# The sample rows' output tile, multiplied into the two partition halves of one bank

**Profile.** How to read it: one execution, slowest core, us unless ns; L and a number is a source line. 1 busy time by engine, 2 the same in 40 slices (tenths; PEclk the granted TensorE clock), 3 DMA queues, 4 the chain that set the end, 5 groups by cost and what they waited for, 6 DMA issues and landing times.

```text
span 337.4 us, 5521 instructions; the slowest of 8 cores (332.9 to 337.4 us)
## 1 busy us (share of the span) xinstructions
PE 289.6 (86%) x1723; PEld 148.2 (44%) x1723; DVE 191.1 (57%) x355; ACT 114.4 (34%) x207; POOL 111.5 (33%) x164
## 2 busy tenths in 40 slices
PE   0345739999999999999999999999999999998840
PEld 0222314444444444444455454446555558764420
DVE  0351015445573554287878839478746657476881
ACT  2511014207452234313543156524224523321330
POOL 7493055213523531042326342313322131241210
PEclk9999958999999999999999999999999999999995
DMA  6999999999998984349335725115560012346223
GB/s 160 210 157 173 162 164 151 160 190 255 208 207 151 174 158 82 100 82 315 121 96 153 191 90 158 54 62 80 172 187 2 31 64 69 119 99 184 99 87 126
DMA packets 22992, 46.47 MB, mean 138 GB/s; under 512 B 10930, under 2 KB 11314, under 8 KB 21940
## 3 DMA queue, kind: packets, MB, share of 16 engines
q0 software_dynamic: 6624, 21.24, 35.5%
q1 hardware_dynamic: 16340, 24.89, 26.0%
HBM read 50.76 MB, written 8.85 MB: 177 GB/s over the span
## 4 chain that ended last, share of the span: by engine, by line
PE 59%; DMA 25%; DVE 5%; issue 4%; POOL 3%; DVEq 1%; ACT 1%; SPq 1%; POOLq 0%; ACTq 0%
PE pb L489 36%; PE pb L720 14%; DMA win_bf<-win_l 12%; DMA wada<-wada_l 10%; PE pb L608 7%; DMA xa<-x_s 2%; DVE ob L818 1%; PE pb L672 1%; POOL xa L317 1%; DMA hT<-xn 1%; DVE ob L736 1%; DVE ob L737 1%; DVE tmp L682 0%; PE pb L415 0%; POOL wh L355 0%
## 5 line engine op out<-in xcount | busy, mean ns | idle before, releaser
L489 PE MATMUL pb<-hT,win_bf 128*128 128x512 bf16 (+3 forms) x680 | 126.0, 342 | 1.6 <-DMA win_bf<-win_l 1.3
L489 PEld LDWEIGHTS pb<-hT,win_bf 128*128 128x128 bf16 x680 | 66.0, 98 | 57.9 <-issue 2.8
L720 PE MATMUL pb<-wout_bf,yT 128*128 128x512 bf16 (+1 forms) x256 | 58.1, 379 | 2.8 <-DVE tmp L663 1.3
L489 PE MATMUL pb<-hT,wh 128*128 128x512 bf16 (+3 forms) x280 | 55.9, 363 | 2.8 <-DVE hT L435 2.8
L565 POOL TENSOR_TENSOR yT<-tmp,tmp 128x512 bf16<-128x512 f32 (+3 forms) x20 | 23.3, 1164 | 61.4 <-DVE tmp L560 32.3
L489 PEld LDWEIGHTS pb<-hT,wh 128*128 128x128 bf16 x280 | 28.2, 101 | 29.3 <-issue 9.8
L546 DVE SCALAR_TENSOR_TENSOR tmp<-spad,pv,tmp 128x512 f32<-128x512 f32 (+2 forms) x40 | 27.0, 674 | 21.0 <-ACT tmp L537 13.8
L692 POOL TENSOR_TENSOR yT<-tmp,tmp 128x512 bf16<-128x512 f32 (+3 forms) x20 | 22.0, 1099 | 49.8 <-DVE tmp L682 24.7
L720 PEld LDWEIGHTS pb<-wout_bf,yT 128*128 128x128 bf16 (+1 forms) x256 | 23.9, 98 | 30.6 <-issue 3.7
L749 ACT ACTIVATE junk<-ob 128x1024 bf16<-128x1024 f32 (+1 forms) x16 | 16.9, 1053 | 40.3 <-DVE ob L739 40.3
L608 PE MATMUL pb<-wv_bf,hT 128*128 128x512 bf16 (+1 forms) x136 | 30.3, 379 | 0.0
(11 more groups left out here) (96 smaller groups left out, 255.0 us busy)
## 6 DMA issues: line engine op xcount, KB each, us to landing
y_p<-ob SPq DMA_DIRECT2D x15, 512.0 KB, 2.8
xc<-x_p SPq DMA_DIRECT2D x14, 512.0 KB, 6.5
wada<-wada_l POOLq DMA_DIRECT2D x6, 1024.0 KB, 34.7
xa<-x_p POOLq DMA_DIRECT2D x10, 512.0 KB, 38.4
win_bf<-win_l POOLq DMA_DIRECT2D x17, 256.0 KB, 41.7
xa<-x_p SPq DMA_DIRECT2D x8, 512.0 KB, 6.6
wout_bf<-wout_l POOLq DMA_DIRECT2D x2, 1024.0 KB, 59.4
wh<-winh_l POOLq DMA_DIRECT2D x4, 256.0 KB, 26.6
```

The lines of the kernel that those rows point to most:

```text
L489: ii = pe.matmul(bk.t[:, 0:B.N], lhsT=wsl(m, k), rhs=hT[B.h][:, k, 0:B.N], start=(k == 0), stop=(k == 7))
L720: ii = pe.matmul(bk.t[R, :], lhsT=yT[B.y][:, k, ti * 128:ti * 128 + P], rhs=wout_bf[:, n, k, :], start=(k == 0), stop=(k == 7))
```

**Old kernel.**

| what | value |
|---|---|
| time, median of 3 runs | 337.69 us |
| lowest of 3 runs | 336.74 us |
| the profiled execution, slowest core: its span | 337.4 us |
| spans of the eight cores | 332.9 to 337.4 us |
| PE busy | 289.6 us (86%) |
| DVE busy | 191.1 us (57%) |
| ACT busy, POOL busy | 114.4 us (34%), 111.5 us (33%) |

**Computes.**

```python
def mixer_layer(x, c, ...):                      # x: (B, T, 1024)
    shift, scale, gate = split(silu(c) @ w_ada + b_ada)
    h = rms_norm(x, g_norm) * (1 + scale) + shift
    h_a, b_a, c_a, z_a, u_b, v_b, z_b = split(h @ w_in)      # 7 x 512 columns
    y_a = b_a * dwconv3(c_a * h_a) * silu(z_a)
    v_n = layer_norm(v_b, g_v, b_v)
    y_b = u_b * chunk_spatial_mix(v_n, w_s, b_s) * silu(z_b)
    y = concatenate([y_a, y_b]) @ w_out                      # (B, T, 1024)
    return x + gate * y, new_buf, v_n
# both groups: y_out = rms_norm(x + gate * y, g_final)
# prompt: 8 x 2048 rows; sample: 128 sequences x 4 rows, each with its own gate
```

**Change tried.** For the sample tile the two column halves of the output projection go into the two partition halves of one bank: columns 0 to 511 of the 64 rows into partitions 0 to 63, columns 512 to 1023 into partitions 64 to 127. The input rows, the gate and the closing work follow that layout, so C_s1 and C_sq act on 128 partitions and 512 columns. Each half's sum of squares is sent to the other partition half by a transfer of one value per partition, and C_s2 adds the two. C_s3 scales and stores each half by itself. So that the gate comes out in this layout, the stationary operand of gate_ada is 192 columns wide (sample, prompt, sample), and each half takes 128 of them. The scale and offset of v get other places in memory.

```diff
     def C_mm(B, i, k0, k1):
         ti, P, kind = B.tiles[i]
+        if kind == "s":
+            bk = nbank()
+            cst[(B.i, i)].append(bk)
+
+            def fs(pe):
+                for k in range(8):
+                    for n in range(2):
+                        ii = pe.matmul(bk.t[64 * n:64 * n + 64, :], lhsT=yT[B.y][:, k, ti * 128:ti * 128 + P],
+                                       rhs=wout_bf[:, n, k, :], start=(k == 0), stop=(k == 7))
+                return ii
+            op("pe", fs, r=[("yT", B.y, k) for k in range(8)] + [("wout", 0), ("wout", 1)], w=[bk.res])
+            return
...
     def C_s1(B, i, sq=True):
+        if kind == "s":
+            (xt, xr), xr1, bk = cst[(B.i, i)]
...
+            op("dve", lambda e: e.tensor_tensor(out=o[:, 0:512], in0=bk.t[:, :], in1=gate_s[:, 0:512], op=ALU.mult),
+               r=[bk.res, ("gate_s", 0), ("gate_s", 1)], w=[ores])
+            op("dve", lambda e: e.tensor_tensor(out=o[:, 0:512], in0=o[:, 0:512], in1=xt[:, 0:512], op=ALU.add),
+               r=[ores, xr, xr1], w=[ores])
...
     def C_sq(B, i):
+        if kind == "s":
+            op("act", lambda e: e.activation(out=junk[:, 0:512], in_=o[:, 0:512], func=AF.Square,
+                                             accum_out=st[:, 0:1]), r=[ores], w=[sres, "junk"])
+            for h in range(2):
+                op("sp", lambda e, h=h: e.dma_start(out=st[64 * h:64 * h + 64, 2:3],
+                                                    in_=st[64 - 64 * h:128 - 64 * h, 0:1]),
+                   r=[sres], w=[("ssx", h)], dma=True)
+            return
...
     def C_s2(B, i):
+        if kind == "s":
+            op("dve", lambda e: e.tensor_tensor(out=ss, in0=ss, in1=st[:, 2:3], op=ALU.add),
+               r=[sres, ("ssx", 0), ("ssx", 1)], w=[sres])
...
     def C_s3(B, i):
+        if kind == "s":
+            def fn(e):
+                for n in range(2):
+                    H = slice(64 * n, 64 * n + 64)
+                    ii = e.scalar_tensor_tensor(out=o[H, 0:512], in0=o[H, 0:512], scalar=st[H, 1:2],
+                                                in1=gf_bc[H, 512 * n:512 * n + 512], op0=ALU.mult, op1=ALU.mult)
+                return ii
+            op("dve", fn, r=[ores, sres, "gf_bc"], w=[ores])
+            for n in range(2):
+                store(y_s[:, 512 * n:512 * n + 512], o[64 * n:64 * n + 64, 0:512], [ores], ("out_ys", n))
+            return
...
     def fl(e):
-        e.tensor_copy(out=lgx[:, :, 0:64], in_=silucT[:, :, 0:1].to_broadcast([128, 8, 64]))
-        return e.tensor_copy(out=lgx[:, :, 64:128].rearrange("p k (s i) -> p k s i", i=4),
-                             in_=silucT[:, :, 1:17].unsqueeze(3).to_broadcast([128, 8, 16, 4]))
+        e.tensor_copy(out=lgx[:, :, 64:128], in_=silucT[:, :, 0:1].to_broadcast([128, 8, 64]))
+        for q in (0, 128):
+            ii = e.tensor_copy(out=lgx[:, :, q:q + 64].rearrange("p k (s i) -> p k s i", i=4),
+                               in_=silucT[:, :, 1:17].unsqueeze(3).to_broadcast([128, 8, 16, 4]))
+        return ii
```

More of the change, by code:

```diff
@@ L245, in build_nc @@
     gate_s = A("gate_s", [128, D], F32)
-    gv_bc, bv_bc = gate_s[0:64, 0:512], gate_s[0:64, 512:1024]
     bsT = A("bsT", [128, 4, 128], F32)
@@ L254, in build_nc @@
     silucT = A("silucT", [128, 8, 17], BF16)
-    lgx = A("lgx", [128, 8, 128], BF16)
+    lgx = A("lgx", [128, 8, 192], BF16)
     shT = A("shT", [128, 8, 17], F32)
@@ L268, in build_nc @@
     vnS = A("vnS", [64, 512], F32)
+    gv_bc = gate_s[0:64, 512:1024]
     sel = vn_bf[3][0:2, 0:128]
@@ L645, in scale_v @@
                 op("act", lambda e: e.copy(out=vn_s[:, :], in_=vz[0:P, :]), r=[vzr], w=["vn_s"])
[L646 to L649, removed]
+                op("pool", lambda e: e.tensor_tensor(out=vz[0:P, :], in0=vz[0:P, :], in1=gv_bc, op=ALU.mult),
+                   r=[vzr, "gv_bc"], w=[vzr])
+                op("pool", lambda e: e.tensor_tensor(out=vnS[:, :], in0=vz[0:P, :], in1=vnS[:, :], op=ALU.add),
+                   r=["vnS", vzr], w=["vnS"])
                 store(nvs[:, :], vnS[:, :], ["vnS"], "out_nvs")
@@ L706, in C_load @@
             xt, xr = xa[spare], ("xa", spare)
+        if kind == "s":
+            S.alias(("xs1", rc), [xr])
+            for n in range(2):
+                op("sp", lambda e, n=n: e.dma_start(out=xt[64 * n:64 * n + 64, 0:512], in_=x_s[:, 512 * n:512 * n + 512]),
+                   w=[xr] if n == 0 else [("xs1", rc)], dma=True)
+            cst[(B.i, i)] = [(xt, xr), ("xs1", rc)]
+            return
         load("sp", xt[R, :], src, xr)
@@ L727, in C_s1 @@
         R = slice(64, 128) if kind == "s" else slice(0, 128)
+        if kind == "s":
+            (xt, xr), xr1, bk = cst[(B.i, i)]
+            ro = nxt("o", NOB)
+            o, ores = ob[ro], ("o", ro)
+            st, sres = nstat()
+            op("dve", lambda e: e.tensor_tensor(out=o[:, 0:512], in0=bk.t[:, :], in1=gate_s[:, 0:512], op=ALU.mult),
+               r=[bk.res, ("gate_s", 0), ("gate_s", 1)], w=[ores])
+            op("dve", lambda e: e.tensor_tensor(out=o[:, 0:512], in0=o[:, 0:512], in1=xt[:, 0:512], op=ALU.add),
+               r=[ores, xr, xr1], w=[ores])
+            cst[(B.i, i)] = (o, ores, st, sres)
+            if sq:
+                C_sq(B, i)
+            return
         (xt, xr), b0, b1 = cst[(B.i, i)]
@@ L829, in fn @@
                 for k in range(8):
-                    ii = pe.matmul(bk.t[:, :], lhsT=lgx[:, k, :], rhs=wada[n][:, k, :],
+                    ii = pe.matmul(bk.t[:, :], lhsT=lgx[:, k, 64 * n:64 * n + 128], rhs=wada[n][:, k, :],
                                    start=(k == 0), stop=(k == 7))
@@ L833, in gate_ada, with fd @@
             op("pe", fn, r=[("wada", n), "lgx"], w=[bk.res])
-            def fd(e, bk=bk, sl=sl):
-                e.tensor_tensor(out=gate_s[64:128, sl], in0=bk.t[64:128, :], in1=gate_p[64:128, sl], op=ALU.add)
-                return e.tensor_tensor(out=gate_p[0:64, sl], in0=bk.t[0:64, :], in1=gate_p[0:64, sl], op=ALU.add)
+            hs, hp = slice(64 * n, 64 * n + 64), slice(64 - 64 * n, 128 - 64 * n)
+            def fd(e, bk=bk, sl=sl, hs=hs, hp=hp):
+                e.tensor_tensor(out=gate_s[hs, 0:512], in0=bk.t[hs, :], in1=gate_p[hs, sl], op=ALU.add)
+                return e.tensor_tensor(out=gate_p[hp, sl], in0=bk.t[hp, :], in1=gate_p[hp, sl], op=ALU.add)
             op("dve", fd, r=[bk.res, "bg_p"], w=[("gate_s", n), ("gate_h", n)])
-            op("sp", lambda e, sl=sl: e.dma_start(out=gate_p[64:128, sl], in_=gate_p[0:64, sl]),
+            op("sp", lambda e, sl=sl, hs=hs, hp=hp: e.dma_start(out=gate_p[hs, sl], in_=gate_p[hp, sl]),
                r=[("gate_h", n), ("gate_s", n)], w=[("gate_p", n)], dma=True)
@@ L973, in late_loads_2 @@
         load("sp", gv_bc, g_v.partition_broadcast(64), "gv_bc", g)
-        load("sp", bv_bc, b_v.partition_broadcast(64), "bv_bc", g)
+        load("sp", vnS[:, :], b_v.partition_broadcast(64), "vnS", g)
     nb = len(PB)
```

**Predicted.** TensorE was taken to bound the stretch from 274.85 to about 307 us, VectorE the tail after it. 337.69 - 1.6 + 0.13 gave about 336.2 us, 8 times in 10 between 334.6 and 337.9.

**Effect.** Run time stayed within half a per cent, down by 0.46%.

The changed kernel takes 335.03 us (median), the kernel before measured beside it 336.73 us. The ratio is 0.9954, 95% interval [0.9937, 0.9971], so 1.0 to 2.1 us less. That is within 2%, clear of the scatter, and inside the predicted range.

The account below looks back on a forecast made before the run.

Parts of the forecast that it names:

- The overlap was priced from the right rows: Sample tile on TensorE: eight overlapping pairs at 0.216 us plus about 0.12 once, 1.85 us instead of 3.45.
- That takes 1.6 us from the path: Sample tile on TensorE, taken to lie on the chain of waits: its shortening takes 1.6 us off that chain.
- the end should shift with TensorE: Last input rows' load follows the scaling at 297.31, itself behind TensorE's projections, so loads, VectorE's tail and end move along.
- The sample close on VectorE loses about 1.3 us (...), but off the path: Sample tile's close: one 0.69 us multiplication and half of a 1.22 us addition go, without shortening the path.
- The give-back of 0.13 us: VectorE's tail: one 64x1024 scaling of 1.28 us becomes two of 512 columns, 1.41 us, costing 0.13 us.
- The two small transfers were early enough: Exchange of the sums of squares: it has some 15 us before its result is read.
- The slower case: Halves do not overlap at 512 columns and exchange transfers delay last input rows some 2 us: about 339.7 us; no chance given.

**Why the prediction was right, and where its path was wrong.**

The forecast was 336.2 us, 1.5 us under the 337.69 it started from; the time fell by 1.70 us, from 336.73 to 335.03. Two parts of the change make that fall together. On TensorE the two column halves of the sample tile overlap, so the tile takes 1.83 us instead of 3.55. On VectorE the sample tile's close (the gate multiplication and the addition of the input rows) became 1.18 us shorter. The stretch from the tile's first pass to VectorE's last scaling fell from 53.20 to 51.83 us on the best of the eight cores.

- With the overlap but the close done in instructions of 64 partitions, 0.64 us longer than the old close, the stretch took 54.13 us, and the time was that of the kernel before (ratio 1.0012, interval 0.9994 to 1.0030).
- With the short close but the halves kept from overlapping, the tile took 3.80 us and the stretch 53.37: nothing gained on the best core. The time still fell a little (ratio 0.9980, interval 0.9963 to 0.9997, so 0.1 to 1.2 us), and in the profiled executions the cores that wait for input rows ended earlier (mean stretch 53.41 us against 53.77).

So on a core that does not wait for input rows neither part was shown to gain alone. How the 1.70 us of device time divide between them is not settled more closely.

The steps of the prediction, one by one:

- **The overlap was priced from the right rows.** It was read from small products of the kernel before that already wrote alternate partition halves, where a further pair of passes cost the time of one pass. The forecast was 1.85 us for the tile and 1.6 saved; it took 1.83 us instead of 3.55. The Trainium skill states in "TensorEngine Tiling (Array Packing)", section Key Properties, that different tiles can work in parallel: "Tiles operate independently". The trace agrees, 1.83 against 3.55 us.
- **"That takes 1.6 us from the path" and "the end should shift with TensorE" failed in part.** After the change the path is no longer TensorE's. VectorE's chain, which begins when the store of an earlier output tile frees the buffer, starts the close 4.23 us after the first pass, whenever TensorE is done. The scaling after which the last input rows are loaded follows VectorE's chain too: with the eight passes of one half ahead of the other's the tile took 0.89 us longer, and that scaling came 20.83 us after the first pass, against 20.85. Of the 1.72 us the stretch shows 1.37 on the best core (1.51 in the mean). With an output buffer of its own for the sample tile, which needs no such wait, the stretch fell by another 0.44 us, to 51.39, the time to 334.05 us, and the path was TensorE's again.
- **"The sample close on VectorE loses about 1.3 us (...), but off the path" failed.** The size was near (1.18 us to VectorE's next scaling), the place was wrong. With the halves in two banks, so that the gate multiplication took one more instruction of 0.69 us, the stretch grew by 0.69 us. Had the close stayed as it was, the rows give only some 0.3 us of gain up to the third tile's scaling, and the exchange's addition behind it takes that back (an estimate, not run). The reading went wrong because the chain of the kernel before names only the chain that ended last. VectorE's was close: ahead of that scaling it waited 0.46 us for TensorE, where after the change it is 0.10 us from one instruction to the next. The Trainium skill has the general form in "TensorEngine Tiling (Array Packing)", section PSUM Bottleneck: "Tiling speeds up TensorE but not PSUM evacuation". Those 0.69 us, of an instruction that reads the tile's result from its bank, agree with it.
- **The give-back of 0.13 us was mis-sized, and put on the wrong instruction.** The forecast took it for the scaling of the sample rows in two halves. From the third tile's scaling to the end the best core takes 30.97 us instead of 30.57, 0.40 more. Without the exchange of the sums of squares 0.35 us of the stretch came back. The two small transfers were early enough, as forecast, but the one-element addition behind them was left out of the sum: it made VectorE's way from the third tile's scaling to its next product 2.31 us instead of 1.99. The pair of half scalings took 1.50 us instead of 1.28, but without the exchange the best core's way to the end is 30.63 us, 0.06 over the kernel before, so next to nothing of that arrived.
- **The slower case did not come.** It had the halves not overlap and the exchange hold up the last input rows by some 2 us. The halves overlap at 512 columns, and the exchange does not hold up the input rows: with it taken out, the stretch fell by 0.35 us.

That the forecast was so near is in part luck, since two errors offset: it took VectorE's gain for worthless, and TensorE's for a gain that needs no other.

**What to carry to other kernels.**

When a stretch is made shorter on the engine that binds it, look for the second chain before the gain is booked: here VectorE's was about 0.36 us behind, and what fed it was the landing of a store into a ring of three buffers. Spreading a tile over 64 partitions instead of 128 takes VectorE twice as many instructions of the same price: 64 partitions by 512 columns took 0.69 us, as 128 by 512 did. A layout that fills all partitions was worth 1.18 us in the close here, against 0.32 for the addition of the exchange. A run that slows one engine by a known amount measures its slack: of 0.89 us more on TensorE 0.45 arrived.

**What the runs showed of the hardware.**

- Passes to two partition halves overlap also when they are issued in turn, eight and then eight: the tile took 2.72 us. The single passes show it on every core: four start alone, four start within 0.03 us of another, and four start alone again, so the sixteen have twelve starting times, 0.19 to 0.22 us apart. With one full-width pass of 64 columns between them the tile took 3.80 us, 0.25 more than 16 passes one behind the other.
- Two halves in one bank and two halves in two banks took the same 1.83 us.
- Two halves in one partition half, in two banks, took 3.55 us (the kernel before): the partition half decides, not the bank.
- A small VectorE instruction can take 0.63 to 0.68 us instead of about 0.15 beside a GpSimd product: the copy of 128x2 took 0.63 us before and 0.16 after, the addition of 128x1 took 0.68 after, and each slow one ended within 0.03 us of GpSimd's L565, which took 1.57 us there and 0.72 in other places of the same size. Which of the two engines holds the other up, and by what, is not settled by these runs. Taking the instruction away gave back 0.32 us, not 0.68.
